# Moving the weight residual of the gated linear attention stage from VectorE to GpSimd

### Which function is being tuned?

```python
def hgrn2_mixer(h, w_in, lower_bound, norm_gain, w_o):
    proj = h @ w_in                        # 1024 -> 4096
    q, f, i, g = jnp.split(proj, 4, axis=-1)
    q = jax.nn.silu(q)
    forget = lb + (1.0 - lb) * jax.nn.sigmoid(f)
    log_f = jnp.log(forget)
    k = -jnp.expm1(log_f)
    o = hgrn2_chunk_scan(heads(q), heads(k), heads(i), heads(log_f))   # 8 heads of 128
    o = rmsnorm(o, norm_gain).reshape(bsz, seq, D_MODEL)
    o = o * jax.nn.sigmoid(g)
    return o @ w_o
```

### What does the change do?

In the gated linear attention stage GpSimd makes both `w_hi` and `w_lo` of each of the 32 units (from the stage's third unit to the second unit of the output matrix that follows), with the helper `split` that has served only the first two units of the kernel. VectorE's `split_low` at slots 0, 4, 8 and 12 is gone. Since `w_rounded` isn't counted up in those units, later waits on it are lower by 32. All other stages keep the old division of the work.

```diff
@@ -578,6 +578,15 @@
                         nc.gpsimd.tensor_scalar(w_hi[:, slot], w_raw[:, slot], 1.0, 1.0, ALU.mult,
                                                 ALU.mult).then_inc(w_rounded, 1)
 
+            def split_units(first_unit, halves):
+
+                pool.wait_ge(w_split, first_unit + 2)
+                with pool.Fori(0, halves) as i:
+                    steps.enter(i, 2)
+                    for slot in range(2):
+                        split(first_unit // 2 + i, slot, 8)
+                    steps.leave(halves)
+
             pool.sem_inc(w_split, 2)
             pool.sem_inc(w_rounded, 2)
             pool.sem_inc(wf_split, 1)
@@ -608,7 +617,9 @@
                 round_units(half + 1, U_GU0 // 2)
                 round_units(half + 1 + U_GU0 // 2, (U_LAYER - U_GU0) // 2)
                 steps.leave(LAYERS)
-            round_units(U2 // 2 + 1, (U_LAST - U2) // 2 - 1)
+            round_units((U_SB + 2) // 2, (U_HG + 2 - (U_SB + 2)) // 2)
+            split_units(U_HG + 2, (U_HGO - U_HG) // 2)
+            round_units((U_HGO + 2) // 2, (U_LAST - (U_HGO + 2)) // 2)
 
 
         @block.tensor
@@ -1202,9 +1213,9 @@
 
                 v.wait_ge(unit_done, 2 * half + slot + 3)
 
-            def split_low(half, slot):
-
-                v.wait_ge(w_rounded, 2 * half + slot + 1)
+            def split_low(half, slot, skipped=0):
+
+                v.wait_ge(w_rounded, 2 * half + slot + 1 - skipped)
                 TT(w_lo[:, slot], w_raw[:, slot], w_hi[:, slot].bitcast(F32), ALU.subtract).then_inc(w_split, 1)
 
             with v.Fori(0, LAYERS) as l:
@@ -1482,7 +1493,7 @@
                     low_part(h_base, j, gains[:, ds(j + (G_B2 + norm * KD), 1)])
                     add_square(squares, added, j, i)
 
-            def add_matrix(u, norm=None, last=False):
+            def add_matrix(u, skipped, norm=None, last=False):
 
                 if norm is not None:
                     steps(v.memset(square_sum, 0.0))
@@ -1491,16 +1502,16 @@
                         steps.wait()
                     for i in range(2):
                         add_tile(u, m, i, norm)
-                        split_low(u // 2 + m + 1, i)
+                        split_low(u // 2 + m + 1, i, skipped)
                 if last:
                     for i in range(2):
                         add_tile(u, KD // 2 - 1, i, norm)
 
-            def mlp(i_mlp, u0, i_norm):
+            def mlp(i_mlp, u0, i_norm, skipped):
                 for kind, c, u in MLP_UNITS:
                     half = (u0 + u) // 2
                     if kind == "down":
-                        add_matrix(u0 + u, norm=2 if i_mlp == 0 and c == 3 else None, last=i_mlp == 1 and c == 3)
+                        add_matrix(u0 + u, skipped, norm=2 if i_mlp == 0 and c == 3 else None, last=i_mlp == 1 and c == 3)
                         continue
                     with v.Fori(0, KD // 2) as m:
                         for i in range(2):
@@ -1511,13 +1522,13 @@
                             v.wait_ge(evacuated[i], half + m + 1)
 
                             STT(hid, gate, 0.0, gate, ALU.max, ALU.mult).then_inc(hid_ready, 1)
-                            split_low(half + m + 1, i)
+                            split_low(half + m + 1, i, skipped)
                             v.wait_ge(mid_hi_ready, g + 1)
                             TT(mid_lo[:, c % 2, ds(2 * m + i, 1)], hid, mid_hi[:, c % 2, ds(2 * m + i, 1)].bitcast(F32),
                                ALU.subtract).then_inc(mid_ready, 1)
 
-            add_matrix(U_SBO, norm=1)
-            mlp(0, U_M1, 1)
+            add_matrix(U_SBO, 0, norm=1)
+            mlp(0, U_M1, 1, 0)
 
 
             low, ex, lb, rest = (lower[:, n] for n in range(4))
@@ -1645,9 +1656,6 @@
                         if k == 12:
                             take(half + 3, 0)
                             TT(hvraw, acc[0][:], rstd[:], ALU.mult).then_inc(evacuated[0], 1)
-                    if (current and k == 0) or (following and k in (4, 8, 12)):
-                        u = (5, 6, 7, 8)[k // 4]
-                        split_low(half + u // 2, u % 2)
 
             def hg_normed(i):
 
@@ -1673,8 +1681,9 @@
             hg_head(KD // 2 - 1, 1, following=False)
             hg_normed(KD - 1)
             hg_low(KD - 1)
-            add_matrix(U_HGO, norm=3)
-            mlp(1, U_M2, 3)
+            v.wait_ge(w_split, U_HGO + 4)
+            add_matrix(U_HGO, (U_HGO - U_HG), norm=3)
+            mlp(1, U_M2, 3, (U_HGO - U_HG))
 
 
         @block.scalar
```

### What did one profiled run look like?

The page is one execution under the profiler, slowest core; times in us unless marked ns, Lnnn a source line. Parts: engine busy times, 40 slices in busy tenths (PEclk is TensorE's granted clock), DMA queues, the critical chain, the costliest instruction groups (busy, mean ns, idle before and its releaser), DMA issues.

```text
span 2779.2 us, 38664 instructions
## 1 busy us (share of the span) xinstructions
PE 2668.7 (96%) x12281; PEld 2095.7 (75%) x12281; DVE 1632.9 (59%) x2674; ACT 751.9 (27%) x1450; POOL 461.4 (17%) x463
## 2 busy tenths in 40 slices
PE   6999899999799989999889999999999999999999
PEld 4676688887577668888667777888888887788887
DVE  6765666464675566645555555644547888564452
ACT  2333223120333332211144442100014555310000
POOL 4111121112111111111110001111111111111111
PEclk8999999999899999999999999999999999999999
DMA  3221233333122123333211112333332222233333
GB/s 92 62 61 47 66 101 97 93 98 99 46 61 61 54 68 98 98 97 93 82 38 46 46 46 61 98 98 96 95 96 75 56 60 61 61 98 98 95 95 98
DMA packets 417268, 214.77 MB, mean 77 GB/s; under 512 B 6819, under 2 KB 416014, under 8 KB 417166
## 3 DMA queue, kind: packets, MB, share of 16 engines
q1 hardware_dynamic: 416144, 212.89, 26.6%
q10 hardware_dynamic: 1022, 0.58, 0.1%
HBM read 211.34 MB, written 2.10 MB: 77 GB/s over the span
## 4 chain that ended last, share of the span: by engine, by line
PE 86%; DVE 7%; issue 3%; ACT 2%; DMA 0%; DVEq 0%; POOL 0%; SPq 0%; ACTq 0%; POOLq 0%
PE acc L627 73%; PE sc L729 2%; PE sc L1042 1%; PE sc L899 1%; DVE xT L1335 1%; PE tp L748 1%; PE sc L883 1%; PE po L771 1%; ACT h_hi L1702 1%; PE po L912 1%; DVE w_lo L1208 1%; PE po L945 1%; PE aux L938 1%; PE tp L883 0%; DVE scratch L1145 0%
## 5 line engine op out<-in xcount | busy, mean ns | idle before, releaser
L627 PE MATMUL acc<-h_hi,w_hi 128*128 128x512 f32 x2048 | 840.8, 411 | 52.5 <-DVE h_lo L1137 35.7
L578 POOL TENSOR_SCALAR w_hi<-w_raw 128x1024 fp32r<-128x1024 f32 x398 | 423.7, 1065 | 2296.3 <-PE acc L627 2296.3
L627 PE MATMUL acc<-h_hi,w_lo 128*128 128x512 f32 x2048 | 804.6, 393 | 0.0
L627 PE MATMUL acc<-h_lo,w_hi 128*128 128x512 f32 x2048 | 803.2, 392 | 0.0
L627 PEld LDWEIGHTS acc<-h_hi,w_hi 128*128 128x128 f32 x2048 | 387.4, 189 | 188.2 <-DVE h_lo L1137 52.9
L1208 DVE TENSOR_TENSOR w_lo<-w_raw,w_hi 128x1024 fp32r<-128x1024 f32 x398 | 484.9, 1218 | 67.7 <-POOL w_hi L578 67.3
L627 PEld LDWEIGHTS acc<-h_hi,w_lo 128*128 128x128 f32 x2048 | 387.1, 189 | 84.5
L627 PEld LDWEIGHTS acc<-h_lo,w_hi 128*128 128x128 f32 x2048 | 388.5, 190 | 75.4 <-issue 3.9
L627 PE MATMUL acc<-mid_hi,w_hi 128*128 128x512 f32 x1120 | 439.4, 392 | 5.2 <-DVE mid_lo L1662 3.2
L627 PE MATMUL acc<-mid_lo,w_hi 128*128 128x512 f32 x1120 | 438.3, 391 | 0.0
L627 PE MATMUL acc<-mid_hi,w_lo 128*128 128x512 f32 x1120 | 437.9, 391 | 0.0
(11 more groups left out here) (309 smaller groups left out, 2684.0 us busy)
## 6 DMA issues: line engine op xcount, KB each, us to landing
w_raw<-in_mlp_w_dram SPq DMA_DIRECT2D x128, 512.0 KB, 4.1
w_raw<-in_w_in_dram SPq DMA_DIRECT2D x48, 512.0 KB, 3.9
w_raw<-in_w_gate_dram SPq DMA_DIRECT2D x44, 512.0 KB, 3.8
w_raw<-in_w_up_dram SPq DMA_DIRECT2D x44, 512.0 KB, 3.8
w_raw<-in_w_down_dram SPq DMA_DIRECT2D x32, 512.0 KB, 4.2
w_raw<-in_hg_w_in_dram SPq DMA_DIRECT2D x32, 512.0 KB, 4.1
w_raw<-in_sb_w_qkv_dram SPq DMA_DIRECT2D x24, 512.0 KB, 3.8
w_raw<-in_w_out_dram SPq DMA_DIRECT2D x16, 512.0 KB, 4.1
```

Of the source, the lines that this page charges most:

```text
L578: nc.gpsimd.tensor_scalar(w_hi[:, slot], w_raw[:, slot], 1.0, 1.0, ALU.mult, ALU.mult).then_inc(w_rounded, 1)
L627: mm = pe.matmul(bank[:], w[:, k], r[:, k], start=(k == 0 and i == 0), stop=(k == k_tiles - 1 and i == 2))
```

### How long did it take before?

| | before |
|---|---|
| median of 3 runs | 2783.95 us (2780.61 to 2784.08) |
| the profiled execution | 2780.96 us, span 2779.2 us |
| PE busy | 2668.7 us (96%) |
| VectorE (DVE) busy | 1632.9 us (59%) |
| ScalarE (ACT) busy | 751.9 us (27%) |
| GpSimd (POOL) busy | 461.4 us (17%) |
| L578 GpSimd rounding into w_hi, x398 | 423.7 us, mean 1065 ns |
| L1208 VectorE residual into w_lo, x398 | 484.9 us, mean 1218 ns |

### What happened to the run time?

Slower: a run takes 1.9% more time than it did.

The kernel after takes 2836.14 us (median of four runs, 2831.45 to 2839.14) against 2783.84 us before (median of four): a ratio of 1.0191, 95% interval 1.0176 to 1.0207, some 52 us slower. Slower was forecast, but the time lies above the range of 2783 to 2824 us.

The account below looks back on a forecast made before the run. TensorE was taken to bound the kernel, VectorE close behind. Per head, VectorE loses 8.6 us against 4.9 saved; 2.3 of the net 3.7 reaches TensorE, some 18 us over eight heads: 2802 us, range 2783 to 2824.

Parts of the forecast that it names:

- That TensorE bounds the stage, and VectorE's relief could give at most some 5 us: Gated linear attention stage: TensorE busy 34.75 of a head's 35.44 us; freeing VectorE wholly returns about 0.7 us a head.
- That VectorE is held during GpSimd's subtraction: Where GpSimd subtracts, a VectorE operation ends when the subtraction does, losing about 2.15 us; four make 8.6 us a head.
- That only the subtraction holds VectorE: Two VectorE operations taking 4.12 us together were read as held by GpSimd's subtraction; its rounding was given no hold.
- That of 3.7 us more a head, 2.3 reach TensorE: VectorE goes from 30.0 to about 33.7 us a head; 2.3 us of that reaches TensorE, some 18 us over eight heads.
- That VectorE would really be relieved (2780 us): Other side: long operations at the start were not contention, TensorE's waits for VectorE vanish; faster by over 0.2%: chance 0.06.

### Why was the prediction wrong in size?

The main cause: a GpSimd instruction that reads SBUF holds VectorE's operations with two SBUF inputs until it ends, and two such holds a head lie in the chain of VectorE for which TensorE waits at the cross-block product. Making the weight residual on GpSimd takes 2.40 us a unit and costs VectorE about 2.1 us, where VectorE's own residual took 1.22 us. The stage grew by 52.6 us: 33.2 us of TensorE's waits, and 19.4 us because its clock was low behind them. With GpSimd making such subtractions for nobody, and VectorE keeping its residuals, the kernel went from 2783 to 2849 us (one run); that is the holding by itself, with nothing moved.

- **That TensorE bounds the stage, and VectorE's relief could give at most some 5 us: not tested, and somewhat low.** In the stage before, TensorE was outside its busy time for 10.6 of 299.2 us, 5.7 us of it ahead of the cross-block product. No run relieved VectorE.
- **That VectorE is held during GpSimd's subtraction: right.** The 32 residuals taken away were 39.0 us, which leaves 242.9 - 39.0 = 203.9 us of VectorE's work in the stage; it measured 271.5 us, so each of the 32 units cost it (271.5 - 203.9) / 32 = 2.1 us, as forecast (2.15). In a steady head VectorE measured 34.5 us where 33.7 was forecast. A held operation doesn't end with the subtraction, as the forecast had it, but 0.3 us (128x256) or 0.55 us (128x512) behind it. The Trainium skill, "SBUF — State Buffer", section "Who interferes with whom", says that an instruction of VectorE with two SBUF inputs contends with one of GpSimd that reads SBUF, and that one with at most one SBUF input outside the two-port modes doesn't. By that rule the trace agrees: a 0.41 us operation took 2.27 us inside a subtraction, while a copy with one input in PSUM took its usual 0.43 us inside the same one.
- **That only the subtraction holds VectorE: a misreading, and a hold left out.** The two operations of 4.12 us at the kernel's start were not both held by a subtraction. The first took 2.68 us and ended at 20.76 us, 0.55 us behind the subtraction; the second ended at 22.20 us, 0.53 us behind the rounding that ran from 20.18 to 21.67 us. So GpSimd's one-input form holds too. In the kernel after a rounding falls into the cross-block chain and adds 0.65 us there, and with the subtraction replaced by two one-input passes the kernel still took 2810.9 us.
- **That of 3.7 us more a head, 2.3 reach TensorE: wrong, the step that failed.** The forecast netted the time saved against the time lost over the whole head, and took a share of the rest without a row behind it. But they don't lie in the same place. GpSimd starts on a unit when TensorE frees its slot, and two of the four times a head that is where VectorE prepares the operands of the cross-block product, for which TensorE waits next. Only one of the four residuals had been in that chain. Two holds of 2.0 and 2.2 us and the rounding's 0.65 us stand there against 0.6 us of real relief, and TensorE's wait grew by 4.2 us a head, from 0.52 to 4.73 us: more than the whole net of 3.7. Outside the chain VectorE had slack: ahead of its first operation of a head it waited 33.0 us in 7 heads after, 12.7 us in 8 before. Over the stage the waits ahead of the cross-block product grew from 5.7 to 34.9 us, 29.2 of the 33.2 us. With one of the two subtractions in the chain held back until the operands were made, the kernel took 2820.6 instead of 2836.1 us, VectorE and GpSimd as busy as without the delay.
- **A term missing from the sum: the clock, 19.4 us.** The forecast priced waits by their length alone. Behind each of the eight waits the last cross-block matmuls ran slow, and in the heads looked at the granted clock was 0.50, that is 1.2 GHz, for some 3 us or more; TensorE's busy time for the same matmuls grew from 288.6 to 308.0 us. With six operations of VectorE that nobody needs put into the chain and GpSimd left as it was, the kernel took 2838.2 us with a granted clock of 0.91 in the stage, where the change had 0.92 and the kernel before 1.00: a wait is enough, with no added work on GpSimd. The waits of that run were longer, 43.7 against 34.9 us in all, and its busy time grew by 22.4 us. The Trainium skill, "TensorE: Matmul & The Clock Gate", section "HAM oscillation — how this bites in real kernels", describes a loop whose every round waits for data and whose matmuls then start again at the low clock; the trace agrees, all 16 of the last cross-block matmuls took 634 ns instead of 379.
- **That VectorE would really be relieved (2780 us): fell.** VectorE was busy for 28.6 us more. The long operations at the start of the kernel end 0.53 to 0.55 us behind GpSimd's instruction, as the held ones of the same size do in the stage, so they were most likely held in the same way.

18 us had been forecast for the whole. Either error alone would have left the time within the range: 2784 + 33 = 2817 us, or 2784 + 18 + 19 = 2821 us.

What stays open: TensorE's waits at the level matmuls grew from 2.9 to 7.8 us, and no run separates the holds inside the levels from the rest. Nor is it shown from which length a wait lowers the clock: with waits of 2.58 us ahead of the product the last cross-block matmuls took 634 ns in three heads and 379 in four.

### What carries over to other kernels?

Work moved from VectorE to GpSimd is not priced by GpSimd's idle time but by how long its instructions read SBUF while VectorE has two-input operations to run: here 2.1 us lost for 1.22 us saved. Then ask where the holds fall, not only how long they are; they fall where GpSimd is released, and here that was inside the chain with the least slack. And a wait of TensorE in each round of a loop can cost more than its length: here waits of 4.7 us a head, 33 us more in all, brought 19 us of slow matmuls, and waits of 0.5 us none.

### What was not expected of the hardware?

- GpSimd's one-input pass of 128x1024 elements (1.05 us) holds VectorE as well: operations of 0.41 to 0.71 us took 1.25 to 1.41 us. The kernel before already had a little of that in its rounding: an operation that takes 0.67 us in the kernel after took 0.92 us at 2165.60 us beside a rounding.
- For the same GpSimd busy time in the stage (111.1 and 112.1 us), short passes cost half of what the long subtraction costs: 27 us against 52.
- In the kernel after, the wait that ended at 2216.84 us left the clock at 1.00 up to the matmul that followed and at 0.50 for the next 3 us; the one that ended at 2173.51 us had already lowered it inside the wait (0.90 over 2168.0 to 2173.5 us), and 2.9 us behind it ran wholly at 0.50.
